# Eight shared weight slots, weights held for token stores, half-token waits and strip sums in a two-block float32 model

## The chip, the cores and the metric

One core of one Trainium2 chip runs the whole program in one launch. The metric is the device time of that core in microseconds, the median of three runs. TensorE, VectorE (DVE), ScalarE (ACT), GpSimd (POOL) and SyncE (SP) each follow their own list of instructions; semaphores tie them together. Everything is float32.

## The reference, cut to what matters

512 tokens of width 1024 go through a first block of two attention and feed-forward layers, and then through a second block: an even mixer (gated delta rule and pooling), an expert layer, a short-convolution mixer, another expert layer, and a last norm. The change lies in the second block, nearly all of it in the two expert layers:

```python
def expert_choice_ffn(h, router, w_gate, w_up, w_down):
    cap = EC_CAPACITY_FACTOR * n // N_EXPERTS                  # 64 tokens for each of 16 experts
    aff = jax.nn.softmax(jnp.einsum('bnd,de->bne', h, router), axis=-1)
    gate, idx = lax.top_k(aff.transpose(0, 2, 1), cap)
    xg = h[bidx, idx]
    hid = jax.nn.silu(xg @ w_gate[e]) * (xg @ w_up[e])         # 1024 -> 512, for each expert e
    y = (hid @ w_down[e]) * gate                               # 512 -> 1024
    return jnp.zeros_like(h).at[bidx, idx].add(y)
```

Around it: `hl2 = modulate(rms_norm(xl, norm_ffn[i]), sh2, sc2)`, `xl = xl + g2 * expert_choice_ffn(hl2, ...)`, and then the next `rms_norm`, which after the second expert layer is the output. Each expert has three matrices of 2 MB, so a layer reads 96 MB of weights.

## The kernel before, in words

The program is a sequence of blocks of instructions; at the end of each all engines meet. The order inside one is written out by hand, engine by engine. `x` holds the residual with features on partitions (8 tiles of 128 x 512), `h` the normed copy.

**Weights** stream through slots of 128 x 2048 (1 MB each), all fetched on SP's queue. `Ring` (L139) hands them out in turn: load n sits in slot n modulo the number of slots, and SP waits before a load until the slot's last reader has freed it (`Slot.fetch`, L122). The first `SHARED = 5` slots are one buffer, `weight_slots`, that outlives the blocks, so a block can fetch the first five loads of the next one (`Ahead.fetch`, L136). The ring's other slots, `weight_ring`, belong to one block. The expert block has 15 slots for 96 loads, the convolution 8 for 16, the even mixer and the first block 5 each. The even mixer keeps its query, key and value tiles in a buffer `qkv` of its own, 128 x 6144.

**An expert block** (`expert_ffn`, L3022) opens with the routing. TensorE finishes the norm's sum and the router's products, turns the logits and the normed tokens; VectorE does the softmax and then `pick` (L2945): eight times the largest eight of each half row (`max`, `max_index`, `match_replace`), then a merge of the two halves into a list of tokens and gates, `slot_i`, `slot_f` and `slot_gate` (L2976 to L2978). ScalarE copies the turned tokens to `h_tok`, GpSimd stores them to DRAM in four pieces of 512 KB (`store`, L2764), and once all four have landed and the list is out it gathers the 128 tokens of the two experts of a round by an indirect DMA (`gather`, L2772), up to three rounds ahead. Meanwhile SP issues, right at the block's start, the small table `iota` and every load whose slot is free.

Eight **rounds** follow, two experts in each. TensorE turns the gathered tokens (`turn_tokens`, L2815); VectorE copies the four lower feature tiles to `tok_T` (`take_tokens`, L2985) and ScalarE the four upper ones (`copy_tokens`, L2896). `wide` (L2834) makes the products with gate (j = 0) and up (j = 1), each in two halves of four feature tiles; 64 matmuls a round. Then the hidden rows are turned, `down` (L2857) makes 32 products, VectorE and ScalarE scale the two halves of the result into `y` (`out_dve`, L3001, and `out_act`), and VectorE writes the round's selector, iota equal to the slot's token (`select`, L3008). `combine` (L2873) multiplies `y` with the selector into one of two banks for each of eight output tiles, and VectorE adds it to `x` (`add`, L3015). Combines of earlier rounds fill the gaps of rounds 2 to 7; those of round 7 stand at the end.

**The norm behind it** (`RowNorm`, L2517) squares each tile of `x` on ScalarE as it is added (L2540), GpSimd folds the first five squares into one tile (L2547), TensorE sums the fold (L2552) and the last three squares (L2556) with a one-column stationary operand into one row; ScalarE copies the row (L2561), four small products turn it to columns (L2566), then square root, Newton step, spreading (L2597) and scaling (L2603). In the last block SP stores the result. `RouteNorm` is the same norm ahead of an expert block; it also makes the router's products, on four strips of 32 columns at once (L2679), and `pick`, a column pattern that adds the four strips up.

## Time and profile before

| | |
|---|---|
| median of 3 runs | 2882.13 us (2881.78 to 2886.6) |
| the profiled execution's own time | 2886.24 us |
| its span, first to last instruction | 2884.4 us |
| TensorE, VectorE, ScalarE, GpSimd busy | 2721.0, 1134.8, 522.3, 546.6 us |
| weight and data traffic | 431.11 MB, 149 GB/s over the span |
| mean granted TensorE clock | 0.974 of full speed |

Times are microseconds from the start of the span, which is 1.84 us shorter than that execution's own time. A row of the chain of waits or of a timeline gives its start, its length, the engine, and the line of the program; PE is TensorE's matmul, PEld its weight load, and a "q" behind an engine's name is its queue of DMA issues. A DMA row in a timeline is the time that the issue takes, a DMA row in the chain of waits is the flight from issue to landing.

### The profile page before, as it was taken

The numbers are of one execution on the slowest core, as the hardware profiler recorded it, in microseconds if no ns is written. First come the engines' busy times: TensorE is split into PE (matmuls) and PEld (weight loads), VectorE is DVE, ScalarE is ACT, GpSimd is POOL, SyncE is SP. The second block draws the span as 40 slices with busy tenths as digits, with TensorE's granted clock in tenths as the row PEclk, the third lists the DMA queues.
The fourth block names the chain that finished last, engine by engine and source line by source line (L and its number), as shares of the span: only waits on it lengthen the run. The fifth ranks groups of instructions, "written<-read, shape, count | busy, mean of one in ns | idle before, by whom it ended". The sixth has DMA issues, their size and how long they took to land. (4 is left out here: it accounts for less than half of the span.)

```text
span 2884.4 us, 35944 instructions
## 1 busy us (share of the span) xinstructions
PE 2721.0 (94%) x15086; PEld 1781.5 (62%) x15086; DVE 1134.8 (39%) x2210; ACT 522.3 (18%) x1160; POOL 546.6 (19%) x379
## 2 busy tenths in 40 slices
PE   7998999999999999999999999789969999996998
PEld 4443467777885446888887645788823337872332
DVE  2315633444312233444433265555232235652223
ACT  1324411000001241100001222433010011011111
POOL 1000002333441010344342300010000014430000
PEclk9999999999999999999999998999979999997999
DMA  8110125775222221222123201000199963218994
GB/s 259 71 71 30 44 76 207 273 271 191 92 85 94 77 84 59 73 88 88 53 108 124 73 16 74 24 19 8 74 366 424 424 280 111 89 70 365 423 424 192
DMA packets 70041, 431.11 MB, mean 149 GB/s; under 512 B 8202, under 2 KB 9017, under 8 KB 25720
## 3 DMA queue, kind: packets, MB, share of 16 engines
q1 hardware_dynamic: 65080, 412.48, 37.2%
q0 software_dynamic: 4800, 16.33, 1.6%
q8 instruction: 120, 1.97, 0.3%
q14 instruction: 41, 0.34, 0.0%
HBM read 422.33 MB, written 13.79 MB: 151 GB/s over the span
## 5 line engine op out<-in xcount | busy, mean ns | idle before, releaser
L461 PE MATMUL bank<-h,weight_slots 128*128 128x256 f32 x912 | 218.8, 383 | 1.1 <-DVE arena L385 1.0
L461 PEld LDWEIGHTS bank<-h,weight_slots 128*128 128x128 f32 x912 | 170.6, 190 | 36.9 <-issue 13.3
L1281 PE MATMUL bank<-h,weight_slots 128*128 128x512 f32 (+2 forms) x464 | 183.9, 549 | 5.8 <-DVE h L267 3.4
L3346 PE MATMUL bank<-h,weight_slots 128*128 128x256 f32 (+1 forms) x576 | 177.3, 464 | 0.0
L616 PE MATMUL bank<-arena,weight_slots 128*128 128x256 f32 x704 | 155.0, 379 | 0.0
L3346 PEld LDWEIGHTS bank<-h,weight_slots 128*128 128x128 f32 x576 | 110.7, 195 | 66.3 <-issue 49.7
L1281 PEld LDWEIGHTS bank<-h,weight_slots 128*128 128x128 f32 (+1 forms) x464 | 86.9, 193 | 97.9 <-issue 88.9
L2834 PE MATMUL bank<-weight_ring,tokens_T 128*64 128x512 f32 x608 | 146.9, 592 | 0.0
L616 PEld LDWEIGHTS bank<-arena,weight_slots 128*128 128x128 f32 x704 | 133.7, 190 | 18.6 <-issue 0.4
L461 PE MATMUL bank<-h,arena 128*128 128x256 f32 x608 | 143.6, 379 | 0.0
L461 PEld LDWEIGHTS bank<-h,arena 128*128 128x128 f32 x608 | 115.5, 190 | 15.7
L2873 PE MATMUL bank<-logits_or_select,h 128*128 128x512 f32 x256 | 117.6, 599 | 2.9 <-DVE logits_or_select L3008 2.9
L421 POOL TENSOR_TENSOR arena<-weight_slots 128x512 f32<-128x512 f32 x38 | 48.4, 1274 | 366.5 <-PE bank L461 323.5
L616 PE MATMUL bank<-arena 128*128 128x256 f32 x528 | 117.1, 379 | 0.0
L319 PE MATMUL bank<-arena,weight_slots 128*128 128x256 f32 (+1 forms) x384 | 116.3, 454 | 0.0
L1281 PE MATMUL bank<-weight_slots,h 128*128 128x512 f32 x256 | 113.3, 597 | 0.0
L2834 PE MATMUL bank<-weight_slots,tokens_T 128*64 128x512 f32 x416 | 109.9, 616 | 3.3 <-issue 3.3
L616 PEld LDWEIGHTS bank<-arena 128*128 128x128 f32 x528 | 100.2, 190 | 14.4 <-issue 0.9
L212 POOL TENSOR_TENSOR arena<-arena 128x512 f32<-128x512 f32 (+1 forms) x22 | 24.3, 1106 | 426.9 <-ACT arena L200 426.0
L2834 PEld LDWEIGHTS bank<-weight_ring,tokens_T 128*64 128x64 f32 x608 | 48.0, 137 | 86.6 <-issue 86.6
L763 DVE COPY arena<-bank 128x512 f32<-128x512 f32 x96 | 61.8, 686 | 90.0 <-PE bank L772 61.4
L2857 PE MATMUL bank<-weight_ring,hidden_T 128*64 128x512 f32 x368 | 92.5, 595 | 4.8 <-DVE hidden_T L2996 4.8
(561 smaller groups left out, 4413.7 us busy)
## 6 DMA issues: line engine op xcount, KB each, us to landing
arena<-in_ada_w SPq DMA_DIRECT2D x48, 1024.0 KB, 4.9
weight_ring<-in_w_down SPq DMA_DIRECT2D x46, 1024.0 KB, 22.3
weight_slots<-in_gu SPq DMA_DIRECT2D x44, 1024.0 KB, 4.9
weight_ring<-in_w_gate SPq DMA_DIRECT2D x40, 1024.0 KB, 23.9
weight_ring<-in_w_up SPq DMA_DIRECT2D x36, 1024.0 KB, 25.4
weight_slots<-in_w_up SPq DMA_DIRECT2D x28, 1024.0 KB, 22.1
weight_slots<-in_w_gate SPq DMA_DIRECT2D x24, 1024.0 KB, 21.9
weight_slots<-in_down SPq DMA_DIRECT2D x32, 704.0 KB, 4.1
```

Of the source, the lines that this page charges most:

```text
L212: g.tensor_tensor(self.rstd[:, lo:hi], before, self.squares[:, (self.number + u) % 4, lo:hi], ALU.add).then_inc(self.folded.sem, 1)
L319: m = pe.matmul(bank, self.slots[i].buf[:, at * P:(at + 1) * P], self.src(c)[:, lo:hi], start=(c == 0), stop=(c == self.kt - 1))
L421: g.tensor_tensor(s1, self.block(q, 1, 0), self.block(q, 1, 1), ALU.add).then_inc(self.summed.sem, 1)
L461: m = pe.matmul(self.bank(q, i), weights[:, c * P:(c + 1) * P], tokens[:, c, :], start=(c == 0), stop=(c == 3))
L616: m = pe.matmul(self.bank(u, name), lhs[:, j * P:(j + 1) * P], rhs, start=(j == 0), stop=(j == self.DEPTH - 1))
L763: v.tensor_copy(self.prob_T[:, c % 2, s, :], self.k.bank[:, 4 + s, :]).then_inc(self.copied.sem, 1)
L1281: m = pe.matmul(out, lhs, rhs, start=(c == 0), stop=(c == last - 1))
L2834: m = pe.matmul(self.k.bank[e * CAP:(e + 1) * CAP, 3 + j, :], self.tok_T[:, r % 2, 4 * half + c, e * CAP:(e + 1) * CAP], slot.buf[:, c * D ...
L2857: m = pe.matmul(self.k.bank[e * CAP:(e + 1) * CAP, 6 + half, :], self.hid_T[:, 2 * fh + f, e * CAP:(e + 1) * CAP], slot.buf[:, at:at + 512 ...
L2873: m = pe.matmul(self.k.bank[:, 2 if n % 2 == 0 else 5, :], self.y[:, self.place(r), c * P:(c + 1) * P], self.sel[:, self.place(r), :], sta ...
L3346: m = pe.matmul(self.bank(n)[:, 0:hi - lo], slot.buf[:, at:at + P], self.h[:, c, lo:hi], start=(c == 0), stop=(c == KT - 1))
```

## The change

- `SHARED` becomes 8: all blocks that fetch ahead fetch eight slots. `weight_slots` is allocated after the first block, whose ring gets five slots of its own; the even mixer's `qkv` tiles are laid into slots 5 to 7. Ring sizes (15, 8, 5) stay. The expert block fetches the convolution's weights in the order 6, 7, 0 to 5.
- SP waits, after the twelve loads of round 0, until all four token stores have landed.
- `wide` with j = 0 waits for VectorE's token copies ahead of its first half and for ScalarE's ahead of its second.
- `pick` leaves out the last `match_replace`.
- `select` comes ahead of `out_dve` in each round.
- `RowNorm` loses the fold on GpSimd. It keeps eight squares, sums four on four column strips between combine 6 and combine 7 of the last group and four at the end, copies 128 rows instead of one, and turns them with the pick column. That column is made later, in `keep_constant`, and kept.

Left out below: the moved name `STRIP`, `RouteNorm`'s unchanged copies of two methods, the counts of semaphore turns, and one more call of `Ring`.

```diff
@@ -105,7 +105,7 @@
     e.wait_ge(turns.sem, turns.at(i))
 
 
-SHARED = 5
+SHARED = 8
 
 
 class Slot:
...
@@ -139,11 +139,11 @@
 class Ring:
 
 
-    def __init__(self, k, stack, slots, loads, ahead=None):
-        self.bufs = [k.weight_slots[:, s, :] for s in range(SHARED)]
-        if slots > SHARED:
-            own = k.sb(stack, "weight_ring", [P, slots - SHARED, SLOT])
-            self.bufs += [own[:, s, :] for s in range(slots - SHARED)]
+    def __init__(self, k, stack, slots, loads, shared=None, ahead=None):
+        self.bufs = [] if shared is None else [shared[:, s, :] for s in range(SHARED)]
+        if slots > len(self.bufs):
+            own = k.sb(stack, "weight_ring", [P, slots - len(self.bufs), SLOT])
+            self.bufs += [own[:, s, :] for s in range(slots - len(self.bufs))]
         self.slots, self.n = slots, 0
         self.sent = len(ahead.landed) if ahead else 0
         self.landed = ahead.landed if ahead else []
...
@@ -2514,16 +2514,17 @@
                                ALU.mult, ALU.mult).then_inc(self.restored.sem, 1)
 
 
+STRIP = 32
+
+
 class RowNorm:
 
 
-    def __init__(self, k, src, gain, scale, shift, dst, squares, folded, fold, added, first):
+    def __init__(self, k, src, gain, scale, shift, dst, squares, rows, pick, added, first):
         self.k, self.src, self.gain, self.scale, self.shift, self.dst, self.squares = k, src, gain, scale, shift, dst, squares
-        self.added, self.first, self.row, self.full = added, first, squares[0:1, 0, :], k.norm_full
-        self.total, self.fold_to, self.direct = folded, fold, KT - fold
+        self.added, self.first, self.rows, self.pick, self.full = added, first, rows, pick, k.norm_full
         self.rms, self.rstd, self.factor_, self.spare = (k.norm_cols[:, i, :] for i in range(4))
-        self.squared, self.summed = Turns(k.flag("norm_squared"), KT), Turns(k.flag("norm_summed"), self.direct + 2)
-        self.folded = Turns(k.flag("key_rope_spread"), fold - 1)
+        self.squared, self.summed = Turns(k.flag("norm_squared"), KT), Turns(k.flag("norm_summed"), 3)
         self.rooted, self.chain = Turns(k.flag("norm_rooted"), 2), Turns(k.flag("norm_chain"), 6)
         self.broad = Turns(k.flag("unit_rows"), 1)
         self.scaled, self.shifted = Turns(k.flag("norm_done"), KT), Turns(k.flag("norm_shifted"), KT)
...
@@ -2535,39 +2536,28 @@
 
     def square(self, a, t):
         a.wait_ge(self.added.sem, self.added.at(self.first + t))
-        if t >= 4:
-            a.wait_ge(self.folded.sem, self.folded.at(max(t - 5, 0)))
-        a.activation(self.squares[:, t % 4, :], self.src[:, t, :], ACT.Square, scale=D ** -0.5).then_inc(self.squared.sem, 1)
-
-    def folds(self, g):
-        for t in range(1, self.fold_to):
-            g.wait_ge(self.squared.sem, self.squared.at(t))
-            if t > 1:
-                g.wait_ge(self.folded.sem, self.folded.at(t - 2))
-            g.tensor_tensor(self.total, self.squares[:, 0, :] if t == 1 else self.total, self.squares[:, t % 4, :],
-                            ALU.add).then_inc(self.folded.sem, 1)
-
-    def sum_folded(self, pe):
-        pe.wait_ge(self.folded.sem, self.folded.at(self.fold_to - 2))
-        pe.matmul(self.k.bank[0:1, 0, :], self.k.ones[:, 0:1], self.total, start=True, stop=False).then_inc(self.summed.sem, 1)
-
-    def sum(self, pe, t):
-        pe.wait_ge(self.squared.sem, self.squared.at(t))
-        pe.matmul(self.k.bank[0:1, 0, :], self.k.ones[:, 0:1], self.squares[:, t % 4, :],
-                  start=False, stop=(t == KT - 1)).then_inc(self.summed.sem, 1)
+        a.activation(self.squares[t], self.src[:, t, :], ACT.Square, scale=D ** -0.5).then_inc(self.squared.sem, 1)
+
+    def sums(self, pe, part):
+        for i in range(4):
+            t = 4 * part + i
+            pe.wait_ge(self.squared.sem, self.squared.at(t))
+            m = pe.matmul(self.k.bank[i * STRIP:(i + 1) * STRIP, 0, :], self.k.ones[:, 0:STRIP], self.squares[t],
+                          start=(part == 0), stop=(part == 1))
+        m.then_inc(self.summed.sem, 1)
 
     def copy_row(self, a):
-        a.wait_ge(self.summed.sem, self.summed.at(self.direct))
-        a.activation(self.row, self.k.bank[0:1, 0, :], ACT.Copy).then_inc(self.rooted.sem, 1)
+        a.wait_ge(self.summed.sem, self.summed.at(1))
+        a.activation(self.rows, self.k.bank[:, 0, :], ACT.Copy).then_inc(self.rooted.sem, 1)
 
     def turn_row(self, pe):
         pe.wait_ge(self.rooted.sem, self.rooted.at(0))
         for i in range(TT):
-            m = pe.matmul(self.k.bank[:, 1, i:i + 1], self.row[:, i * P:(i + 1) * P], self.k.ones[0:1, 0:1], start=True, stop=True)
+            m = pe.matmul(self.k.bank[:, 1, i:i + 1], self.rows[:, i * P:(i + 1) * P], self.pick, start=True, stop=True)
         m.then_inc(self.summed.sem, 1)
 
     def root(self, a):
-        a.wait_ge(self.summed.sem, self.summed.at(self.direct + 1))
+        a.wait_ge(self.summed.sem, self.summed.at(2))
         a.activation(self.rms, self.k.bank[:, 1, 0:TT], ACT.Sqrt, bias=self.k.eps).then_inc(self.rooted.sem, 1)
 
     def full_gain(self, v):
...
@@ -2657,9 +2645,6 @@
         after(v, self.chain, 1)
         v.tensor_tensor(self.wide_router[:, :, 0:EXPERTS], self.router, over(self.full), ALU.mult).then_inc(self.chain.sem, 1)
         v.tensor_tensor(self.shifts, self.router, over(self.shift), ALU.mult).then_inc(self.chain.sem, 1)
-        after(v, self.chain, 3)
-        strips = self.k.ident.rearrange("p (s j) -> p j s", j=self.STRIP)
-        v.tensor_reduce(self.pick, strips[:, 0:EXPERTS, :], AX.X, ALU.add).then_inc(self.chain.sem, 1)
 
     def shift_logits(self, pe):
         after(pe, self.chain, 3)
...
@@ -2670,13 +2655,23 @@
         after(v, self.summed, 0)
         v.tensor_reduce(self.constant, self.k.bank[:, 7, 0:KT * EXPERTS].rearrange("p (c e) -> p e c", e=EXPERTS), AX.X,
                         ALU.add).then_inc(self.chain.sem, 1)
+        strips = self.k.ident.rearrange("p (s j) -> p j s", j=STRIP)
+        v.tensor_reduce(self.pick, strips[:, 0:EXPERTS, :], AX.X, ALU.add).then_inc(self.chain.sem, 1)
+
+    def folds(self, g):
+        for t in range(1, self.fold_to):
+            g.wait_ge(self.squared.sem, self.squared.at(t))
+            if t > 1:
+                g.wait_ge(self.folded.sem, self.folded.at(t - 2))
+            g.tensor_tensor(self.total, self.squares[:, 0, :] if t == 1 else self.total, self.squares[:, t % 4, :],
+                            ALU.add).then_inc(self.folded.sem, 1)
 
     def router_products(self, pe, part):
         if part == 0:
             after(pe, self.chain, 2)
         pe.wait_ge(self.added.sem, self.added.at(self.first + 4 * part + 3))
         for i in range(4):
-            m = pe.matmul(self.k.bank[i * self.STRIP:(i + 1) * self.STRIP, 6, :], self.wide_router[:, 4 * part + i, :],
+            m = pe.matmul(self.k.bank[i * STRIP:(i + 1) * STRIP, 6, :], self.wide_router[:, 4 * part + i, :],
                           self.src[:, 4 * part + i, :], start=(part == 0), stop=(part == 1))
         if part == 1:
             m.then_inc(self.logits.sem, 1)
...
@@ -2817,8 +2818,6 @@
 
     def wide(self, pe, r, j):
         if j == 0:
-            after(pe, self.tok_dve, r)
-            after(pe, self.tok_act, r)
             if r:
                 after(pe, self.hid_copied, r - 1)
             else:
...
@@ -2826,6 +2825,8 @@
         elif r:
             after(pe, self.product, r - 1)
         for half in range(2):
+            if j == 0:
+                after(pe, (self.tok_dve, self.tok_act)[half], r)
             for c in range(4):
                 for e in range(2):
                     slot = self.slots[r][4 * j + 2 * half + e]
...
@@ -2954,10 +2955,12 @@
             v.max(self.best[:, s], left).then_inc(picked.sem, 1)
             v.wait_ge(picked.sem, picked.at(3 * i + 3))
             v.max_index(self.index[:, s], self.best[:, s], left).then_inc(picked.sem, 1)
-            v.wait_ge(picked.sem, picked.at(3 * i + 4))
-            v.match_replace(left, self.best[:, s], left, -1.0).then_inc(picked.sem, 1)
+            if i + 1 < TOP:
+                v.wait_ge(picked.sem, picked.at(3 * i + 4))
+                v.match_replace(left, self.best[:, s], left, -1.0).then_inc(picked.sem, 1)
         token, value, above, mine, other, other_value = self.merged
-        n = 3 * TOP + 3
+        n = 3 * TOP + 2
+        v.wait_ge(picked.sem, picked.at(n - 1))
         v.tensor_copy(other_value, self.best[high, ::-1]).then_inc(picked.sem, 1)
         v.tensor_copy(mine, self.index[low, :]).then_inc(picked.sem, 1)
         v.tensor_copy(other, self.index[high, ::-1]).then_inc(picked.sem, 1)
...
@@ -3022,7 +3025,7 @@
 def expert_ffn(k, x, h, norm, ahead, mod, a, layer, following, out=None):
 
     with ExitStack() as stack:
-        ring = Ring(k, stack, 15, 12 * ROUNDS, ahead)
+        ring = Ring(k, stack, 15, 12 * ROUNDS, k.weight_slots, ahead)
         sel = k.sb(stack, "logits_or_select", [P, 6, SEQ])
         aff = k.sb(stack, "aff", [P, TT, EXPERTS])
         stats = k.sb(stack, "softmax_stats", [P, 3, TT])
...
@@ -3040,8 +3043,9 @@
                     (aff, stats[:, 0, :], stats[:, 1, :], stats[:, 2, :], left[:, :], best, index[:, :], [merged[:, i, :] for i in range(6)], slot_i[:, :], slot_f[:, :],
                      slot_gate[:, :], h_tok, tok, tok_T, hid, hid_T, y, sel))
         last = out is not None
-        then = RowNorm(k, x, *following, tok[:, 0:2, :].rearrange("p a b -> p (a b)").rearrange("p (n t) -> p n t", n=4), tok[:, 2, 0:SEQ], 5,
-                       m.added, m.added.n - KT)
+        flat, flat_T = tok[:, :, :].rearrange("p a b -> p (a b)"), tok_T[:, :, :, :].rearrange("p a b c -> p (a b c)")
+        squares = [flat[:, t * SEQ:(t + 1) * SEQ] for t in range(6)] + [flat_T[:, t * SEQ:(t + 1) * SEQ] for t in range(2)]
+        then = RowNorm(k, x, *following, squares, flat_T[:, 2 * SEQ:3 * SEQ], norm.pick[:, 0:1], m.added, m.added.n - KT)
         if last:
             stored = Turns(k.store, KT, 16)
         coming = None if last else Ahead(k, 8, 16)
...
@@ -3051,8 +3055,10 @@
                 sp.dma_start(iota[:, :], a["token_iota"]).then_inc(m.iota_in.sem, 16)
                 for r in range(ROUNDS):
                     m.fetch(sp, r, a[f"w_gate{layer}"], a[f"w_up{layer}"], a[f"w_down{layer}"])
+                    if r == 0:
+                        after(sp, m.stored, TT - 1)
                 if not last:
-                    for s in range(SHARED):
+                    for s in (6, 7, 0, 1, 2, 3, 4, 5):
                         after(sp, *ring.freed[s][0])
                         coming.fetch(sp, s, a["sc_in"][s])
                 if last:
...
@@ -3066,7 +3072,6 @@
                     m.store(g, t)
                 for r in range(ROUNDS):
                     m.gather(g, r)
-                then.folds(g)
 
             @block.tensor
             def _(pe):
...
@@ -3095,9 +3100,9 @@
                     m.down(pe, r)
                 for g, c in COMBINE[ROUNDS]:
                     m.combine(pe, g, c)
-                then.sum_folded(pe)
-                for t in range(then.fold_to, KT):
-                    then.sum(pe, t)
+                    if c == KT - 2:
+                        then.sums(pe, 0)
+                then.sums(pe, 1)
                 then.turn_row(pe)
                 if last:
                     then.spread(pe)
...
@@ -3144,8 +3149,8 @@
                     m.take_hidden(v, r)
                     for g, c in fill[-1:]:
                         m.add(v, g, c)
+                    m.select(v, r)
                     m.out_dve(v, r)
-                    m.select(v, r)
                 then.full_gain(v)
                 for g, c in COMBINE[ROUNDS]:
                     m.add(v, g, c)
...
@@ -3600,7 +3605,8 @@
 
     vec = k.vec
     with ExitStack() as stack:
-        lat, ctx = k.sb(stack, "qkv", [P, 12, SEQ]), k.sb(stack, "kv_ctx", [P, 8, CTX])
+        lat = k.weight_slots[:, 5:8, :].rearrange("p a b -> p (a b)").rearrange("p (i t) -> p i t", t=SEQ)
+        ctx = k.sb(stack, "kv_ctx", [P, 8, CTX])
         zp, o = k.sb(stack, "z_pool", [P, 8, SEQ]), k.sb(stack, "o", [P, DN_HEADS, SEQ])
         state = k.sb(stack, "state", [P, 2, 2, DN_HEADS, DK])
         at, n = offsets(DELTA)
...
@@ -3613,7 +3619,7 @@
         running, before = k.sb(stack, "running_sums", [8, 2, BLOCKS]), k.sb(stack, "sums_before", [8, 2, BLOCKS])
         full = k.sb(stack, "full_gain", [P, 2, KT])
         rows = k.sb(stack, "gate_rows", [P, 6 * (SEQ + CTX)])
-        ring = Ring(k, stack, 5, 10)
+        ring = Ring(k, stack, 5, 10, k.weight_slots)
         work = k.sb(stack, "delta_work", [P, 3072])
         ctx_squares = Carve(work[:, :])(4, CTX)
         qk_squares = Carve(work[:, :])(4, SEQ)
...
@@ -4435,12 +4441,12 @@
         k.gate_scratch = nc.dram_tensor("gate_scratch", (2, CHUNKS, 2, DN_HEADS, CHUNK), F32).ap()
         k.growth_scratch = nc.dram_tensor("growth_scratch", (2, TT, DN_HEADS, P), F32).ap()
         k.tables2 = nc.dram_tensor("tables2", (HEADS, P, TABLE_W), F32).ap()
-        k.weight_slots = k.sb(ctx, "weight_slots", [P, SHARED, SLOT])[:, :, :]
         ctx_mod = k.sb(ctx, "ctx_modulation", [P, 2 * KT])
         sigmoid = k.sb(ctx, "cond_sigmoid", [P, 2 * KT])
         k.norm_cols, k.norm_full = k.sb(ctx, "norm_cols", [P, 4, TT]), k.sb(ctx, "norm_full", [P, KT])[:, :]
         k.join_pairs, k.join_cols = k.sb(ctx, "join_pairs", [P, KT + 2, 2])[:, :, :], k.sb(ctx, "join_cols", [P, 5, TT])[:, :, :]
         join = first_block(k, x, h, a, constants, vectors, ctx_mod[:, :], sigmoid[:, :])
+        k.weight_slots = k.sb(ctx, "weight_slots", [P, SHARED, SLOT])[:, :, :]
         second_block(k, x, h, a, join, ctx_mod[:, :], out)
 
 
```

## Rows read from the trace of the kernel before

**Rows 1.** The page: the span, and busy time of TensorE (PE) and its weight loads (PEld).

```profile
span 2884.4 us, 35944 instructions
...
PE 2721.0 (94%) x15086; PEld 1781.5 (62%) x15086; DVE 1134.8 (39%) x2210; ACT 522.3 (18%) x1160; POOL 546.6 (19%) x379
```

**Rows 2.** The chain of waits, head of the second expert stage: start, length, what.

```profile
2599.23 15.33 DMA tokens<-h
...
2615.32 7.97 DMA tokens<-tokens,slot_token
...
2623.34 1.13 PE bank L2815 x4
...
2625.87 1.08 issue
2626.95 16.24 PE bank L2834 x64
...
2652.91 13.73 PE bank L2834 x64
```

**Rows 3.** Timeline of GpSimd (POOL), first expert stage; idle before in brackets.

```profile
2101.67 0.53 POOL L2764 DMA_DIRECT2D tokens<-h  x1 [0.62 <-ACT h L2888]
2117.47 1.04 POOL L2772 DMA_INDIRECT tokens<-tokens,slot_token  x1 [15.26 <-DMA tokens<-h]
```

**Rows 4.** Timeline of VectorE (DVE), same stage: last match-replace and slot list.

```profile
2110.25 0.08 DVE L2958 MATCH_VALUE_LOAD left<-best,left 48x8 f32 x1
2110.32 0.40 DVE L2958 MATCH_REPLACE8 left<-best,left 48x256 f32<-48x256 f32 x1
...
2113.07 0.17 DVE L2976 CAST slot_token<-bank 128x8 uint32<-128x8 f32 x1 [0.70 <-PE bank L2802]
```

**Rows 5.** Timeline of TensorE (PE), same stage: the gathered tokens are turned.

```profile
2125.09 1.97 PE L2815 MATMUL bank<-constants,tokens 128*128 128x128 f32 x8 [12.07 <-DMA tokens<-tokens,slot_token]
```

**Rows 6.** Timeline of SP's queue, same stage: the first load into a freed slot.

```profile
2134.61 0.33 SPq L122 DMA_DIRECT2D weight_slots<-in_w_gate  x1
```

**Rows 7.** Windows: length, busy time by engine (count), granted clock, DMA share, GB/s.

```profile
2078.00:2088.00 10.00, 10.00 (x48) 7.25 (x48) 0.97 (x2) 1.26 (x2) 1.85 (x2) 1.00 0.00 0
2088.00:2100.00 12.00, 9.30 (x67) 6.16 (x65) 5.78 (x22) 6.46 (x12) 1.16 (x2) 1.00 0.78 293
2100.00:2117.40 17.40, 0.69 (x9) 0.50 (x8) 11.77 (x47) 1.38 (x3) 1.06 (x2) 0.57 1.02 418
2117.40:2126.20 8.80, 1.11 (x5) 1.11 (x6) 0.00 (x0) 0.00 (x0) 2.95 (x3) 0.50 0.99 413
...
2134.60:2342.00 207.40, 205.00 (x892) 77.12 (x890) 43.98 (x80) 20.10 (x43) 3.79 (x4) 1.00 1.01 420
```

**Rows 8.** Line L2772, all 16 gathers: their time from issue to landing.

```profile
DMA to landing us min/median/max: 4.1/8.2/9.9
```

**Rows 9.** Timelines of TensorE, ScalarE, VectorE, end of stage 2; strips ahead of stage 1.

```profile
2859.36 7.87 PE L2873 MATMUL bank<-logits_or_select,h 128*128 128x512 f32 x16 [1.45 <-DVE logits_or_select L3008]
2868.42 1.02 PE L2552 MATMUL bank<-tokens,constants 128*1 128x512 f32 x2 [1.19 <-POOL tokens L2547]
...
2868.05 0.63 ACT L2540 ACTIVATE tokens<-x 128x512 f32<-128x512 f32 x1 [0.23 <-DVE x L3015]
2872.05 0.59 ACT L2561 ACTIVATE tokens<-bank 1x512 f32<-1x512 f32 x1 [3.37 <-PE bank L2556]
...
2858.63 0.48 DVE L3008 TENSOR_SCALAR logits_or_select<-iota,slot_token_f 128x512 f32<-128x512 f32 x1
...
2082.89 1.06 PE L2679 MATMUL bank<-x,constants 128*32 128x512 f32 x8
2083.77 1.02 PE L2686 MATMUL bank<-delta_work,constants 128*1 128x512 f32 x2
```

22 lines of the change are left out of this document (13 added, 9 removed).

## The prediction, made before the kernel was run

> **What bounds the kernel now.** I read the page first. TensorE is busy for 2721.0 of 2884.4 us [rows 1], so almost every stage is a queue of matmuls, and a change saves time only where TensorE stands still or where it does work that goes away. The reader is to see in the page that there are some 160 us of idle TensorE in all; the question is how much of that lies where the diff reaches, and that is in the two expert stages (2090 to 2377 and 2587 to 2884 us).
>
> The chain of waits, read in order of time, is the second view [rows 2]. At the head of the second expert stage it leaves TensorE for 24 us: the last store of the normed tokens flies for 15.33 us, the first gather for 7.97 us, then come eight transposes, the copies of the tokens, 1.08 us of "issue", and the first products, which take 16.24 us where a later round takes 13.73 us. The timeline of GpSimd [rows 3] shows the same in the first expert stage: last store issued at 2101.67, gather at 2117.47, and TensorE takes the gathered tokens at 2125.09 [rows 5]. The timeline of VectorE [rows 4] tells what the gather could have waited for instead: the slot list is out at 2113.07 + 0.17 = 2113.24. So the gather leaves 4.2 us late, held by the stores alone.
>
> The third view is the table of windows [rows 7]. From 2100 to 2117.4 the DMA engines are full (share 1.02, 418 GB/s), and they stay so until 2126.2. What fills them are the ten weight loads that SP puts out at the stage's head, ahead of stores and gathers. From 2078 to 2088, before the stage, they move nothing. No PE product waits for weights: after 2134.6 the chain holds matmuls only, though the DMA engines then run full for 207 us as well (420 GB/s). Last, the end of the stage [rows 9]: the last square is done at 2868.05 + 0.63 = 2868.68, yet ScalarE copies the row of sums at 2872.05 only.
>
> **Part 1: three more shared slots.** SP's last fetches of the mixer ahead become eight loads of 1.05 MB, not five. In the first expert stage three more take 3 x 1.05 MB at 420 GB/s, about 7.5 us, and the idle 10 us before 2088 hold them [rows 7]. In the second one the slots come free with the mixer's last products; the eighth goes out some 2 us before the stage and adds at most a few tenths of a us to its queue. So the stage opens with four loads instead of ten, plus the small iota table. The expert ring stays at 15 slots, and all 15 were full before the first product already: the first reload is at 2134.61 [rows 6], after the DMA engines had run dry. A bigger head start thus buys nothing by itself; what it buys is a clear road for stores and gather. Without the idle stretch it would cost the same 7.5 us it saves. Between expert stage 1 and the convolution the same three slots are loaded earlier, in the order 6, 7, 0 to 5; no product there waits for weights, so I count zero, and their order is harmless because 6 and 7 are free a round earlier. The query, key and value tile laid into slots 5 to 7, the first block's own ring and the moved pick reduction change addresses and one short VectorE operation behind matmuls: zero.
>
> **Part 2: weights held for the stores.** SP now waits after the twelfth load until the four stores have landed. Behind this wait are 84 loads; 81 of them wait for freed slots until 2134.61 in any case, so only three (slots 12 to 14) are really held. When do the stores land? By 2100 the queues had moved 12 us x 293 GB/s = 3.5 MB [rows 7]. What has to go through is 0.26 (iota) + 4 x 1.05 + 4 x 0.52 = 6.55 MB; the remaining 3.05 MB at 418 GB/s end at 2107.3. That is 6 us before the slot list, so the gather is released by VectorE. The list itself comes 0.5 us earlier, since the last match-replace (0.08 + 0.40 us [rows 4]) is gone: gather out at 2112.75 against 2117.47. The three held loads leave at 2107.4, flow from about 2108.3, and end near 2115.8; at 2113.8, a us into the gather, 0.84 MB of them are left.
>
> How long does the gather fly? Bounds from the landings of this line [rows 8]: 4.1 us on quiet queues, about 7.9 in the crowd. In the crowd 8.8 us x 413 GB/s = 3.6 MB passed [rows 7], of which three gathers are 1.6, so 2.0 to 2.1 MB of weights shared the road. In proportion, 4.1 + 3.9 x 0.84 / 2.1 = 5.65 us. Landing at 2118.4 against 2125.05: 6.65 us. For stage 2 I use the lags of stage 1: list at 2599.23 + 11.40 + 0.17 = 2610.80, gather at 2610.3, landing 2615.95 against 2615.32 + 7.97 = 2623.29: 7.35 us. Together **14.0 us**; with 4.1 us of flight 17.1, with 7.9 us 9.5.
>
> The trace has the last store in flight for 15.33 us although the 2.1 MB of all four need 5 us at full rate [rows 2, 7]. By the Trainium skill's page "DMA: Bandwidth & Descriptors" (Queues, rings and completion order) each DMA engine takes turns between the queues that have work, packet by packet, so the tokens get a share beside the weights and don't wait behind them; that would let the stores land near 2107 too, and the sum would be the same. Its fit of 2.0 us plus the bytes over 436 GB/s would give a quiet gather 3.2 us, an estimate; with it the sum would be 1.8 us larger, but the trace's shortest is 4.1.
>
> **Part 3: half the tokens.** The first half of a round's products now waits for VectorE's four copies only. In rounds 1 to 7 both copies hide behind the previous round's down products. In round 0 TensorE stands for the 1.08 us of ScalarE's copies [rows 2]; it starts that much earlier, but still at the lower of the clock's two levels (granted 0.50, 1.2 GHz [rows 7]), so that the 64 matmuls take 16.24 instead of 13.73 us. If the clock rises at the same moment as before, only half is gained (0.5 us), if it rises with the products, all of it (1.05). I take 0.8 each, **1.6 us**.
>
> **Part 4: selection ahead of the output copy.** The 0.48 us selector of round 7 [rows 9] sits between the down products and the last combine; ahead of the copy it lies under the down products, half as many as the 64 that take 13.73 us. TensorE began 2859.36; copy and ScalarE's half end near 2858.65, so 0.5 us each, **1.0 us**.
>
> **Part 5: sums on strips.** Gone are the GpSimd fold and the four one-column sums: 2872.05 - 2868.68 = 3.37 us from last square to copy. In their place stand the last strip's two passes (the two of one sum take 1.02 us [rows 9]), so the copy starts 1.05 us after the last square: 2.3 us less. But the first four sums stand between combine 6 and 7. Eight strip passes take 1.06 us, and the next matmul starts 0.88 us after their start (2083.77 - 2082.89). TensorE works there without a gap (16 matmuls in 7.87 us) and VectorE takes combine 7 at once, so the last add slips by 0.9 us. Net 1.4 us each, **2.8 us**. The copy of 128 rows instead of one I leave at 0.59 us, since both are 512 long. Bounds: 0.8 (switching costs and a slower copy) to 2.3.
>
> The row shows no gap from full-width products into the strips and out again [rows 9]. "TensorEngine Tiling (Array Packing)" of the Trainium skill (Key Properties) speaks against the change here: switching the tiling mode drains TensorE. If each of two switches cost the 0.17 us by which a pass outlasts its pitch, the sum would be 0.7 us smaller for both stages; the trace doesn't show it.
>
> **The sum.** 14.0 + 1.6 + 1.0 + 2.8 = 19.4 us. All of it is on TensorE's chain, and each expert stage after its first product is one unbroken queue, so it reaches the end. Span 2884.4 - 19.4 = 2865.0. The profiled execution took 2886.24 us, 1.84 beyond its span and 4.11 above the median of the runs (2882.13), so the median becomes 2862.7: **about 2863 us**.
>
> **The rivals.** *A: the crowd moves along.* The three held loads meet the gather in full (stores later than 2107), and it flies 7.9 us: 9.5 + 1.0 (half the clock) + 1.0 + 1.6 = 13 us, 2869. For it: the held loads still overlap the gather by 2 us. Against: there is less than half as much of them. *B: a quiet road.* Gather 4.1 us, all of part 3, no price for the inserted sums: 17.1 + 2.1 + 1.0 + 4.6 = 25 us, 2857. *C: the weight stream takes over.* A round needs 12.6 MB of weights and 0.5 MB of gathered tokens, 31 us at 420 GB/s, while TensorE goes through its last seven rounds in 207.4 us, 29.6 each [rows 7]; the ring's lead pays the difference. If products start 8 us earlier and the reloads don't, products starve by what exceeds the lead: the head gain of 15.6 is lost, only the tail's 3.8 stays, 2878. Against: the first reload hangs on the first product, so both move together, and the ring is full at 2116, before the products start. *D: slower.* SP's new wait is the place: slots 12 to 14 are needed when round 1 begins, 26 us after the first product (2652.91 against 2626.95 in stage 2). It decides once the stores land later than about 2650, 50 us after the last one's issue. Landed at 2660, the slots fill at 2663 and round 1 begins 10 us later than now; 20 us in both stages less the tails' 3.8 is +16, 2898. The byte count leaves no room for that. *E: nothing*, 2882: the gather waits for something I don't see that lands at the same time.
>
> **Chances and range.** Forecast with its bounds (2859.5 to 2866) 0.55, A 0.18, B 0.15, C 0.05, E 0.04, D or an unforeseen loss 0.03. The range has to take in A and B: 2856 to 2870. A measurement of this kernel tells about 0.2% (5.8 us) from no change. Faster by more than that: forecast, A, B and part of C, 0.93; within it 0.04; slower 0.03.
>
> **What would show it.** Gather issued right after the slot list, stores landed in under 7 us from the last issue, gather in flight 5 to 6.5 us, VectorE's copies as the releaser of the first products, three loads between 2107 and 2116 of stage 1, no L2547 fold in the end, ScalarE's row copy about 1 us after the last square and combine 7 about 0.9 us later than its place. Wrong would be: stores that still take over 10 us, first products that wait for weights, a stretch of products slower than 13.73 us per 64 at full clock, or a changed time in the first block.

## The result, and the profile of the changed kernel

| | before | changed |
|---|---|---|
| median | 2881.95 us (6 runs, 2877.19 to 2886.63) | 2871.01 us (6 runs, 2869.55 to 2873.56) |
| ratio | | 0.9959, 95% interval 0.9949 to 0.9969 |
| profiled execution, its span | 2886.24, 2884.4 us | 2869.82, 2868.0 us |

The change is worth 11.8 us by the ratio (0.0041 x 2881.95). I had forecast 19.4 us, 2863 us in a range of 2856 to 2870: the direction was right, the time just outside the range.

The page, against [rows 1]; GpSimd has eight folds less and TensorE 16 passes more.

```profile
span 2868.0 us, 35950 instructions
...
PE 2716.9 (95%) x15102; PEld 1783.4 (62%) x15102; DVE 1132.7 (39%) x2206; ACT 522.7 (18%) x1160; POOL 535.4 (19%) x371
```

The two spans differ by 16.4 us, more than the medians (10.9). The first expert stage already begins 4.84 us earlier (its first load, `iota`, leaves at 2089.79 before, 2084.95 after). The windows 1760 to 1780 of the two kernels, the one of before first, show most of that: TensorE is busy throughout, but at a granted clock of 0.66 in one execution and 0.91 in the other, in a stretch whose instructions are the same. The traces don't tie this to the change: over all of them `iota` leaves either at 2083.9 to 2085.6 us (eight traces) or at 2088.8 to 2091.5 (six), and the later group holds the kernel before as well as four variants of the changed kernel.

```profile
1760.00:1780.00 20.00, 20.00 (x39) 9.64 (x38) 7.25 (x13) 1.05 (x2) 0.00 (x0) 0.66 0.01 1
```
```profile
1760.00:1780.00 20.00, 20.00 (x82) 10.63 (x80) 9.00 (x15) 1.05 (x2) 0.00 (x0) 0.91 0.03 5
```

So I count each expert stage from its own head, SP's issue of `iota`. The table is read from the timelines of both traces.

| us from the head | stage 1: before, changed | stage 2: before, changed |
|---|---|---|
| head | 2089.79, 2084.95 | 2587.35, 2576.46 |
| gather out | 27.68, 23.22 | 27.97, 23.21 |
| tokens turned | 35.30, 31.67 | 35.99, 31.62 |
| round 1 begins | 64.66, 60.52 | 65.39, 60.50 |
| round 7 begins | 240.43, 236.60 | 241.16, 236.64 |
| the norm's factors are spread | 287.40, 281.98 | 287.81, 281.69 |
| next head, or the end | 497.56, 491.51 | 297.05, 291.54 |

Both stages with what follows them save 6.05 + 5.51 = 11.56 us, which agrees with the ratio. By part: until the tokens are turned 3.63 + 4.37 = 8.0 us; from there to round 1 0.5 + 0.5; from round 1 to round 7 0.3 and 0.4 are lost; the stages' ends, up to the spreading of the norm's factors, save 1.6 + 1.6. Behind that, stage 1 and the convolution save another 0.6, and stage 2 loses 0.6.

The timelines of SP and GpSimd in stage 1, which answer to [rows 3, 6]: the stores have landed when SP issues the three held loads, at 2105.37; 2.8 us later the gather goes out.

```profile
2105.37 1.28 SPq L122 DMA_DIRECT2D weight_ring<-in_w_gate  x3
2125.63 0.33 SPq L122 DMA_DIRECT2D weight_slots<-in_w_gate  x1
```
```profile
2096.83 0.53 POOL L2765 DMA_DIRECT2D tokens<-h  x1 [0.63 <-ACT h L2889]
2108.17 1.03 POOL L2773 DMA_INDIRECT tokens<-tokens,slot_token  x1 [10.80 <-DVE slot_gate L2981]
```
```profile
2116.62 1.97 PE L2816 MATMUL bank<-constants,tokens 128*128 128x128 f32 x8 [8.95 <-DMA tokens<-tokens,slot_token]
```

The chain of waits at the head of stage 2, against [rows 2]: the stores are out of it, the slot list is in it, and the gather flies longer than before.

```profile
2599.40 0.07 DVE slot_token_f L2980
2599.47 0.08 DVE slot_gate L2981
2599.55 0.12 issue
2599.67 8.37 DMA tokens<-tokens,slot_token
2608.04 0.04 issue
2608.08 1.97 PE bank L2816 x8
2610.05 0.65 issue
2610.70 16.70 PE bank L2835 x64
...
2776.94 14.12 PE bank L2835 x64
```

One-microsecond windows of stage 1 (length, busy by engine, granted clock, DMA share, GB/s) show what I had missed. Where the stores begin, the rate drops to 238 GB/s. Nearly all bytes are through at about 2104; what still moves until 2105.0 is a tail of 4 KB token packets, one after the other at 25 GB/s, and SP goes on 0.4 us behind it. From 2106 the held loads fill the road, and they and the gathers keep it full until 2118.

```profile
2096.00:2097.00 1.00, 0.00 (x0) 0.00 (x0) 0.93 (x5) 0.54 (x1) 0.37 (x2) 1.00 0.83 238
...
2103.00:2104.00 1.00, 0.00 (x0) 0.00 (x0) 0.93 (x5) 0.00 (x0) 0.00 (x0) 0.50 0.30 123
2104.00:2105.00 1.00, 0.00 (x0) 0.00 (x0) 0.93 (x4) 0.00 (x0) 0.00 (x0) 0.50 0.06 25
2105.00:2106.00 1.00, 0.00 (x0) 0.00 (x0) 0.90 (x4) 0.00 (x0) 0.00 (x0) 0.50 0.00 0
2106.00:2107.00 1.00, 0.00 (x0) 0.00 (x0) 0.90 (x6) 0.00 (x0) 0.00 (x0) 0.50 0.86 156
```

The packets by queue (packets, MB, share of the 16 engines) show how the first gather fares beside the held loads. It is issued at 2108.17. Until 2112.3 only SP's queue, q1, moves anything; in the window 2112.3 to 2116.6, up to the landing, GpSimd's queue, q0, and SP's have half each.

```profile
q1 hardware_dynamic: 248, 1.78, 102.3%
```
```profile
q0 software_dynamic: 237, 0.91, 51.3%
q1 hardware_dynamic: 123, 0.87, 48.1%
```

The landings of all token stores and of all gathers, the latter against [rows 8]: no store flies 15 us any more, and the gathers' median is 8.4 where it was 8.2.

```profile
DMA to landing us min/median/max: 7.4/8.1/8.8
...
DMA to landing us min/median/max: 4.1/8.4/10.1
```

The end of stage 2, timelines of TensorE, VectorE and ScalarE, against [rows 9]:

```profile
2843.35 7.04 PE L2874 MATMUL bank<-logits_or_select,h 128*128 128x512 f32 x14 [0.85 <-DVE h L3004]
2850.32 1.06 PE L2545 MATMUL bank<-tokens,constants 128*32 128x512 f32 x8
2851.32 1.12 PE L2874 MATMUL bank<-logits_or_select,h 128*128 128x512 f32 x2
...
2853.95 1.04 PE L2545 MATMUL bank<-tokens_T,constants 128*32 128x512 f32 x2 [0.52 <-ACT tokens_T L2539]
```
```profile
2850.43 0.75 DVE L3018 SCALAR_TENSOR_TENSOR x<-bank,vectors,x 128x512 f32<-128x512 f32 x1 [0.36 <-PE bank L2874]
2852.48 0.75 DVE L3018 SCALAR_TENSOR_TENSOR x<-bank,vectors,x 128x512 f32<-128x512 f32 x1 [1.30 <-PE bank L2874]
```

In the kernel before the last two adds stood in one row, 1.61 us for both, so the last began 0.86 us after the one ahead of it:

```profile
2866.41 1.61 DVE L3015 SCALAR_TENSOR_TENSOR x<-bank,vectors,x 128x512 f32<-128x512 f32 x2 [0.36 <-PE bank L2873]
```

After the change the last combines begin 0.6 us sooner after the down products. The last add waits 1.30 us and begins 2.05 us after the one ahead of it, so the inserted sums push it by 1.19 us. From the first of these combines to ScalarE's row copy it is 11.68 us (2855.03 - 2843.35) against 12.69. Behind it a loss appears that I had not counted: the spreading takes 1.92 and 1.71 us in the two stages, against 1.13 and 1.16 before. The granted clock in the window 2858.1 to 2859.9 is 0.64; in the kernel before it was 1.00 while the factors were spread (window 2875 to 2877).

### The profile page after: what moved, and what is told of

Same layout as the page of the kernel before. It is cut to its first block and busy times, and to the rows that moved or that the text cites. A ratio compares the mean times of both kernels' runs of the same rounds, so it can differ in the third digit from the quotient of the medians.

```text
span 2868.0 us, 35950 instructions
## 1 busy us (share of the span) xinstructions
PE 2716.9 (95%) x15102; PEld 1783.4 (62%) x15102; DVE 1132.7 (39%) x2206; ACT 522.7 (18%) x1160; POOL 535.4 (19%) x371
## 5 line engine op out<-in xcount | busy, mean ns | idle before, releaser
L461 PE MATMUL bank<-h,weight_ring 128*128 128x256 f32 x912 | 218.8, 383 | 1.1 <-DVE arena L385 1.0
L461 PEld LDWEIGHTS bank<-h,weight_ring 128*128 128x128 f32 x912 | 170.5, 190 | 36.9 <-issue 13.3
L1281 PE MATMUL bank<-h,weight_ring 128*128 128x512 f32 (+2 forms) x464 | 183.1, 547 | 5.4 <-DVE h L267 3.4
L616 PE MATMUL bank<-arena,weight_ring 128*128 128x256 f32 x704 | 155.0, 379 | 0.0
L3351 PEld LDWEIGHTS bank<-h,weight_slots 128*128 128x128 f32 x576 | 109.7, 193 | 62.6 <-issue 46.8
L1281 PEld LDWEIGHTS bank<-h,weight_ring 128*128 128x128 f32 (+1 forms) x464 | 86.8, 193 | 96.3 <-issue 87.7
L616 PEld LDWEIGHTS bank<-arena,weight_ring 128*128 128x128 f32 x704 | 133.7, 190 | 18.6 <-issue 0.4
L319 PE MATMUL bank<-arena,weight_ring 128*128 128x256 f32 (+1 forms) x384 | 116.3, 454 | 0.0
L1281 PE MATMUL bank<-weight_ring,h 128*128 128x512 f32 x256 | 113.3, 597 | 0.0
L2835 PEld LDWEIGHTS bank<-weight_slots,tokens_T 128*64 128x64 f32 x592 | 48.8, 142 | 86.0 <-issue 85.7
```

The source lines that it names most:

```text
L319: m = pe.matmul(bank, self.slots[i].buf[:, at * P:(at + 1) * P], self.src(c)[:, lo:hi], start=(c == 0), stop=(c == self.kt - 1))
L461: m = pe.matmul(self.bank(q, i), weights[:, c * P:(c + 1) * P], tokens[:, c, :], start=(c == 0), stop=(c == 3))
L616: m = pe.matmul(self.bank(u, name), lhs[:, j * P:(j + 1) * P], rhs, start=(j == 0), stop=(j == self.DEPTH - 1))
L1281: m = pe.matmul(out, lhs, rhs, start=(c == 0), stop=(c == last - 1))
L2835: m = pe.matmul(self.k.bank[e * CAP:(e + 1) * CAP, 3 + j, :], self.tok_T[:, r % 2, 4 * half + c, e * CAP:(e + 1) * CAP], slot.buf[:, c * D ...
L3351: m = pe.matmul(self.bank(n)[:, 0:hi - lo], slot.buf[:, at:at + P], self.h[:, c, lo:hi], start=(c == 0), stop=(c == KT - 1))
```

## The experiments

Each kernel was timed against runs of the kernel before beside it on the same chip; the changed kernel's 0.9959 comes from its own set of runs. In these later sets the kernel before had medians of 2885.22, 2883.63 and 2883.7 us, so ratios are to be compared, not medians: 0.9955 stands for 2869 us on the scale of the first table. The intervals are about 0.3% wide, so a us or two is read from the traces, as distances from the stage's head (stage 1, stage 2).

**The held loads wait for the gather.**

```diff
-                        after(sp, m.stored, TT - 1)
+                        after(sp, m.gathered[0], 0)
```

> The changed kernel with one wait moved: SP holds slots 12 to 14 until the first gather has landed, not until the token stores have. Theory T (the held loads go out 2.8 us ahead of the gather and share its road, so it flies 8.4 us): the gather now flies 4.1 to 5.5 us, TensorE turns the tokens 3 to 4 us earlier after the slot list in both stages, and the time is 6 to 8 us below the changed kernel's 2871.0, near 2864. Rival R1 (the first gather flies 8 us because two more gathers are issued right behind it, or because an indirect gather is so long): flight stays at 8 to 8.5 us, time 2870 to 2872. Rival R2 (the later loads starve the weight stream): flight falls, but products of rounds 4 to 7 wait for weights, and the gain is less than 3 us.

Measured: 2872.86 us, ratio 0.9955 (0.9938 to 0.9971). The gather leaves at 23.22 as before, and tokens are turned at 27.73 and 27.90 against 31.67 and 31.62: the flight is 4.5 and 4.6 us, in stage 2:

```profile
2605.96 4.64 DMA tokens<-tokens,slot_token
```

Theory T holds for the flight. R1 falls, as the two further gathers still follow right behind. But the time does not move: R2. In stage 1 products wait for weights from round 3 on, as TensorE's timeline shows in round 4:

```profile
2238.71 1.39 PE L2835 MATMUL bank<-weight_ring,tokens_T 128*64 128x512 f32 x4
2241.05 3.65 PE L2835 MATMUL bank<-weight_ring,tokens_T 128*64 128x512 f32 x14 [0.95 <-DMA weight_ring<-in_w_up]
```

Round 7 begins at 234.92 and 235.24. Of 5.0 us won by round 1 (55.51 against 60.52) 3.3 are given back. The held loads leave at 27.7 and, with three gathers, need the road until about 40, while the first slot is free again at 35.7.

**No hold at all.**

```diff
-                    if r == 0:
-                        after(sp, m.stored, TT - 1)
```

> The changed kernel without the hold: slots 12 to 14 are fetched at the stage's head, right behind the four loads of round 0. Theory T: 3.1 MB more ahead of the stores, which land about 7 us after they do now (near 27 us after the stage's head, 4 us later than the slot list); the gather then has an empty road and flies 4.1 to 5.5 us, so tokens are turned at about the same time as with the hold, 31 to 32 us after the head: time within 2 us of 2871. Rival R3 (the hold is worth what it was meant for): tokens 3 us later than in the changed kernel in both stages, time near 2877.

Measured: 2871.24 us, ratio 0.9957 (0.9941 to 0.9974). The gather, released by the stores again, leaves at 26.76 and 27.89, flies 4.2 and 4.6 us, and tokens are turned at 30.99 and 32.51: once 0.7 us earlier, once 0.9 later than with the hold. So the hold is worth nothing that these runs can show; R3 falls.

**All eight token copies ahead of the first products.**

```diff
         if j == 0:
+            after(pe, self.tok_dve, r)
+            after(pe, self.tok_act, r)
```
(and without the wait in each half)

> The changed kernel with the first products waiting for all eight token copies again. Theory T (half of the 1.0 us start is lost to the low clock): products start 1.0 us later after the turning, the 64 products take 16.2 us, not 16.7, net 0.5 us a stage, time 2872. Rival: the whole 1.0 us a stage, 2873. The traces tell these apart, the times hardly.

Measured: 2875.72 us, ratio 0.9967 (0.9955 to 0.9978). Products start 3.6 us after the turning, not 2.6; from the turning to round 1 it is 29.46 and 30.13 us against 28.85 and 28.88. So the part is worth 0.6 in one stage and 1.25 in the other, neither theory's value. The 64 products took 16.27 and 16.95 us where theory T said 16.2. The ratio stands for 2872.4 us on the first table's scale, where both theories had it (2872 and 2873), and can't tell them apart.

**All strip sums behind the last combine.**

```diff
                 for g, c in COMBINE[ROUNDS]:
                     m.combine(pe, g, c)
-                    if c == KT - 2:
-                        then.sums(pe, 0)
+                then.sums(pe, 0)
                 then.sums(pe, 1)
```

> The changed kernel with all eight strip sums behind the last combine; none stand between combine 6 and 7. Theory T (the four inserted sums push the last add by 1.0 us, and they would otherwise fit under the last add and square): last add 1.0 us earlier after the down products, row copy 0.5 to 1.0 us earlier in both stages, time 2869 to 2870. Rival R4 (the sums only move: they end as late as before, since TensorE has to do them all after combine 7): row copy at the same time, no change.

Measured: 2872.16 us, ratio 0.9948 (0.9931 to 0.9964). From round 7 to the spread it is 44.19 and 43.85 us against 45.38 and 45.05: 1.2 us less in each stage, more than I expected. That is the 1.19 us by which the inserted sums pushed the last add. The spread itself runs 1.13 and 1.16 us, not 1.92 and 1.71, at a granted clock of 1.00. R4 falls: TensorE makes the sums while VectorE adds and ScalarE squares the last tile.

**Eight slots alone, in the kernel before.** (`SHARED = 8`, the ring's and the tiles' buffers and the fetch order as in the change's diff; the rest of the change left out.)

> The kernel before with one part of the change alone: eight shared slots, fetched ahead (the ring of 15 stays; no hold, both token copies waited for, the old pick, order and last norm). Theory T (the head's gain is nearly all from the shorter queue of loads): seven loads instead of ten ahead of the stores, the last store lands 26.5 to 28 us after the stage's head, the gather flies 4 to 5 us on an empty road, tokens are turned 31 to 32.5 us after the head against 35.3 and 36.0, and the time is 7 us under the kernel before. Theory P (the eight shared slots themselves, by where they lie, lower the DMA rate of the long stretch from 424 to 421 GB/s): the rate here is 421 GB/s too, and the seventh round's products wait about 0.4 us for weights. Rival R5 (the rate falls by another part, or by chance of the run): 424 GB/s. Rival R6 (slots alone bring nothing without the hold): time within 2 us of the kernel before.

Measured: 2879.7 us, ratio 0.9978 (0.9965 to 0.9991), 6.3 us. Tokens turned at 31.71 and 32.58 against 35.30 and 35.99: 7.0 us together, 5.6 left at round 7. The gather flies 4.2 and 4.5 us. Theory T holds and R6 falls: this is nearly all of the head's gain. P holds as far as it went: 421 GB/s, and 0.6 and 0.5 us of waiting in round 6's products.

**Token stores on SP's queue.**

```diff
                     if r == 0:
-                        after(sp, m.stored, TT - 1)
+                        for t in range(TT):
+                            m.store(sp, t)
```
(and no stores on GpSimd's)

> The changed kernel with the four token stores moved from GpSimd's queue to SP's, behind the four loads of round 0 and ahead of slots 12 to 14; the wait for their landing is gone. Theory Q (two queues share the DMA engines so that tokens creep beside weights; in one queue they go in order): the last store lands 18 to 20 us after the head, the three loads leave at 12.3 and end near 25, the gather leaves with the slot list at 23.2 and flies 4.5 to 6, tokens turned at 28 to 29.5 against 31.6, and as the ring is full by 25 the weight stream is not later than now: 4 to 6 us less in all, time 2865 to 2867. Rival R7 (any weights on the road when the gather starts make it fly 8 us): turned at 31 to 32, time as the changed kernel. Rival R2 (the stream is the bound): head gain is given back in rounds 4 to 7, time 2869 to 2871.

Measured: 2870.99 us, ratio 0.9946 (0.9929 to 0.9964). The three loads leave at 12.0, tokens are turned at 29.59 and 30.11, round 7 begins at 234.01 and 234.91: 2.6 and 1.7 us earlier than in the changed kernel. So R2 falls up to round 7, though only 1.0 and 1.4 us of it are left at the next head and at the end. The flight, 6.4 and 6.9 us, lies between Q's and R7's, and so does the turning.

**TensorE kept busy at the head.**

```diff
+                for _ in range(12):
+                    pe.matmul(k.bank[:, 0, :], k.ident, x[:, 0, :], start=True, stop=True)
                 m.place_slots(pe)
+                for _ in range(9):
+                    pe.matmul(k.bank[:, 0, :], k.ident, x[:, 0, :], start=True, stop=True)
                 m.turn_tokens(pe, 0)
```

> The changed kernel with idle TensorE kept busy at the head of each expert stage: 12 extra 128x512 products into a free bank while VectorE picks, 9 while the gather flies; their results are overwritten. Theory T (the first 64 products take 16.7 us only because the granted clock is at 0.5): they now take 13.9 us, the seventh round's products wait no longer than now, since the first reloads leave earlier too, and the time is 5 to 6 us less, 2865 to 2866. Rival R2 (the stream of weights is the bound by now): the products of rounds 4 to 7 wait for what was gained, time 2869 to 2871. Rival R8 (the clock falls all the same, or falls later in the stage for it): no gain.

Measured: 2871.16 us, ratio 0.9950 (0.9934 to 0.9966). In stage 1 the granted clock stays at 1.00 and the first 64 products take 13.96 us; in stage 2 it falls to 0.63 in the window 2614 to 2618, and they take 15.42. Round 1 begins 3.0 and 1.1 us earlier, round 7 only 2.35 and 0.6: round 6's products take 14.89 and 14.61 us instead of 14.22 and 14.28. So T and R2 both have a share: the clock costs the first products up to 2.7 us, and the weight stream takes part of what they win back.

**Stores on SP's queue and all sums last**, run in two sets.

> The changed kernel with the token stores on SP's queue (as in the run of that alone) and all strip sums behind the last combine (as in the run of that alone). If both effects add: 4 to 6 us from the head and 3 to 3.5 from the tails (1.2 us each by the sums and up to 0.7 by a spread at the full clock), time 2861 to 2864. If the weight stream takes the head's part back, 2866 to 2868.

> Stores on SP's queue and all strip sums last, once more with five rounds, beside the kernel with extra products on the same chip. Expected ratio to the kernel before 0.993 to 0.995, that is 3 to 7 us under the changed kernel's 0.9959.

Measured: 2867.79 us, ratio 0.9940 (0.9917 to 0.9962), and 2867.78 us, ratio 0.9945 (0.9932 to 0.9959). Stage 1 to the next head and stage 2 to the end together take 776.0 and 775.3 us against 783.05. Part by part the two effects add: in the first of the two traces round 7 begins 4.4 us earlier over both stages (4.3 with the stores alone), and from there to the spreading it is 2.4 us less (2.4 with the sums alone). The first median lies above the 2861 to 2864 that I expected; its ratio stands for 2864.7 on the first table's scale. The ratios' intervals still touch the changed kernel's.

**The same with TensorE kept busy** (12 and 5 extra products).

> Stores on SP's queue, all strip sums last, and TensorE kept busy at the head of the expert stages (12 and 5 extra products). Theory (the weight stream binds: the last round's products can't start sooner than about 196 us after the first reload): the first 64 products take 14 to 15.5 us instead of 16, the first reload leaves 1 to 2 us earlier, and so does the end of each stage; 1 to 3 us under the same kernel without the extra products, 2863 to 2866. Rival: nothing is left to gain, since rounds 5 to 7 give all of it back.

Measured: 2864.45 us, ratio 0.9940 (0.9926 to 0.9955), the lowest median but not told apart from the one above. It lies in the range that I expected, but not for the reason given: the trace shows no gain. The clock is back at 0.50 when the first products run (16.64 and 16.14 us), after TensorE had idled again before the tokens came, and both stages with what follows take 776.5 us.

**Only the slots' place.** The kernel before, five shared slots, allocated after the first block.

```diff
-        k.weight_slots = k.sb(ctx, "weight_slots", [P, SHARED, SLOT])[:, :, :]
         join = first_block(k, x, h, a, constants, vectors, ctx_mod[:, :], sigmoid[:, :])
+        k.weight_slots = k.sb(ctx, "weight_slots", [P, SHARED, SLOT])[:, :, :]
```

> The kernel before with five shared slots as they were, but allocated after the first block (which gets five slots of its own), as the change does: the slots move in memory, nothing else. Theory P1 (the long stretch runs at 421 GB/s rather than 424 because of where the slots lie): 421 GB/s here, and the seventh round's products wait about 0.1 to 0.4 us for weights. Theory P2 (it comes from having eight shared slots, by the order of loads or the spread of the ring over two buffers): 424 GB/s and no wait, as in the kernel before.

Measured: 2886.72 us once. The windows 2155 to 2285 of the kernel before and of this one differ in the last column, and round 6's products take 14.30 and 14.38 us instead of 13.9:

```profile
2155.00:2285.00 130.00, 128.80 (x564) 48.41 (x561) 28.13 (x53) 13.60 (x30) 2.84 (x3) 1.00 1.01 424
```
```profile
2155.00:2285.00 130.00, 128.80 (x564) 48.56 (x561) 28.29 (x53) 13.77 (x30) 2.84 (x3) 1.00 1.01 421
```

P1 holds: moving the slots is enough. Whether it is the buffer's address or the first block's other layout (its ring now has five slots of its own), and by which mechanism, stays open.

**The inserted sums made twice.**

```diff
                     if c == KT - 2:
+                        for i in range(4):
+                            pe.wait_ge(then.squared.sem, then.squared.at(i))
+                            pe.matmul(k.bank[i * STRIP:(i + 1) * STRIP, 0, :], k.ones[:, 0:STRIP], then.squares[i], start=True, stop=True)
                         then.sums(pe, 0)
```

> The changed kernel with the four strip sums between combine 6 and combine 7 made twice (the first time for nothing): 16 strip passes, not 8. In the changed kernel the eight passes push the last add by 1.30 us, where I had priced 0.88. Theory S (eight passes cost 0.88 us and the two switches between full-width and strip products some 0.4 us, once): the last add slips by about 2.2 us. Rival R9 (strip passes are simply slower here, and no switch costs anything): 2.6 us.

Measured: 2871.6 us once. The last add (VectorE's timeline) now waits 2.16 us where it waited 1.30:

```profile
2853.70 0.75 DVE L3018 SCALAR_TENSOR_TENSOR x<-bank,vectors,x 128x512 f32<-128x512 f32 x1 [2.16 <-PE bank L2874]
```

Eight more passes cost 0.86 us. If the first eight cost as much, 0.33 of the 1.19 us is paid once, at the two switches between full-width and strip products. In all the last add is pushed by 2.05 us, near the 2.2 of S; R9, with 2.6 us or twice 1.19, falls. "TensorEngine Tiling (Array Packing)" of the Trainium skill (Key Properties), that switching the mode drains the engine, agrees with this; I had set it aside.

## Why the prediction was wrong

**Part 1, three more slots.** Right in kind: they clear the road at the head, and alone they bring 7 of the 8 us won there. "Zero" for moved buffers was wrong: the slots' place takes 424 to 421 GB/s, and by itself it makes round 6's products 0.4 and 0.5 us longer.

**Part 2, the gather.** This is the step that failed, 14.0 us forecast and 8.0 measured, in two links. First, the stores' landing: 17.5 us after the head by bytes over a full rate, 20.4 in the trace. The count left out the drop to 238 GB/s and the thin tail of the last packets. The stores still landed ahead of the slot list (23.2); what their lateness did was to send the held loads off late, into the gather. The Trainium skill's page "DMA: Bandwidth & Descriptors" (Anatomy of one DMA) puts most of a DMA's fixed 2 us into the receipt of the last write; from the end of the last token packet to the end of SP's wait this trace has only 0.4 us, so the receipt is not what the count lacked. Second, the gather's flight. I scaled between 4.1 and 8 us by the bytes left, and got 5.65. Held loads that leave only 2.8 us ahead of the gather make it fly 8.4; held until it landed they let it fly 4.5. The delay is not in proportion to the bytes left: beside the loads the gather's first packet moves 4.2 us after the issue, on a quiet road 1.7, and then the two queues share the engines by halves. The slot list released the gather at 23.2 us as forecast. And the hold, which was to win this part together with the slots, won nothing over them: without it the tokens are turned at 30.99 and 32.51 us, with it at 31.67 and 31.62. This is rival A, named with its cause (stores later than 2107, flight 7.9, 13 us), to which I gave 0.18; it had 9.5 us for this part, still 1.5 too many. Why the gather's packets start 2.5 us later beside loads stays open. (One sum beside it was off: a quiet gather of 3.2 us would, by my own proportion, have made the forecast 1.1 us larger, not 1.8.)

**Part 3, half the tokens.** 1.6 us forecast; between turning and round 1 1.0 us is saved. The start is 1.0 us earlier in both stages, and half is lost as the first products run longer (16.7 against 16.2 us), the low end of my bounds. That the earlier start is the reason is not shown: with the same wait the 64 products took 16.9 and 15.3 us in the two stages of the last run, and with the old wait 16.1 to 16.95. Undoing the part cost 0.6 and 1.25 us.

**Part 4, the selector.** 0.5 us each forecast, 0.6 measured.

**Part 5, strip sums.** 1.4 us each forecast, 1.0 measured: the inserted sums cost 1.19 us, not 0.88, with 0.33 for the two switches. That is the 0.17 for a switch that I had named and set aside. The row that I took the 0.88 from leads from the strips into one-column products [rows 9], so it could not show the way back to full width. Behind the last combine the sums would have cost nothing. The slower spreading, 0.8 and 0.55 us, was in no term; with all sums last it is gone as well.

**Rival C.** It was not as far as I put it. I argued that reloads and products move together, so no head gain could starve the stream. That holds nearly where the ring is full before the first slot is freed: from the first reload (40.68 us) to round 7 it is 195.9 us in the changed kernel and 195.6 in the kernel before, and 196.6 where TensorE was kept busy and the first products ran faster. It fails when the held loads are still on the road then (199.3 us with the hold for the gather). The changed kernel waits 0.3 to 0.4 us a stage in round 6, the kernel before nowhere. (A round takes 29.3 us, 175.8/6 from round 1 to 7; the 29.6 that I argued with came from a window of other bounds.)

## What to carry to other kernels

Of a transfer that is held back, ask not only what it clears but when it comes back: here it was released just ahead of the next short transfer on the critical path. Between loads that a full ring needs and short transfers that the path needs, order them in one queue (stores behind the loads needed first, ahead of those needed last), and check that the ring is full before its first slot is freed. Small products in another tile mode belong where the engine idles, not between full-width ones.

## What the hardware showed that I had not expected

- Allocating the weight slots after the first block, whose ring then has a buffer of its own, and nothing else, lowered the rate of a 130 us stretch of 1 MB loads from 424 to 421 GB/s; it was 421 in stage 1 of every kernel of this study whose slots lie there.
- A 0.5 MB gather flew about 4.5 us on a quiet road and 8.4 us beside three 1 MB loads sent 2.8 us ahead of it. Its first packet moved 1.7 us after the issue in the one case and 4.2 us in the other, when 1.8 MB of the loads had passed.
- Two switches between full-width and strip products cost 0.33 us together.
- With TensorE kept busy by products into a free bank, the first 64 products took 13.96 us at a granted clock of 1.00 instead of 16.66; a pause of 2.5 us behind the extra products was followed by 0.50.
